# Ten small products of constants around the spreads of r on the y side

## The chip, the core and the metric

One core of a Trainium2 chip runs the kernel. The metric is device time in microseconds of one execution, as the median of several; lower is better. The engines are TensorE (PE, with its weight loads listed as PEld), VectorE (DVE), ScalarE (ACT), GpSimd (POOL) and SyncE (SP), whose queue issues most of the DMA transfers. Each engine runs its own instructions in order and meets the others through semaphores.

## What is computed

The reference is one inference step of a two-layer decoder for 256 prompt tokens and 64 sample tokens together, so T = 320, with a model width of 1024 and f32 throughout. What matters here is that a layer has four sublayers, and that each ends with an RMSNorm of its result y (the post norm), is added to the residual x, and is followed by an RMSNorm of the new x (the pre norm of the next sublayer):

```
def rmsnorm(x, g):
    y = x * rsqrt(mean(x * x, axis=-1) + EPS)
    return y * g

h = x + 0.5 * rmsnorm(swiglu(rmsnorm(x, n_f1_pre), ...), n_f1_post)       # stage 0
h = h + rmsnorm(mix(rmsnorm(h, n_mix_pre), ...), n_mix_post)               # stage 1
h = h + 0.5 * rmsnorm(swiglu(rmsnorm(h, n_f2_pre), ...), n_f2_post)        # stage 2
h = h + rmsnorm((p_emb @ w_ple_proj) * sigmoid(rmsnorm(h, n_ple_pre) @ w_ple_gate), n_ple_post)   # stage 3
```

## The kernel before

Activations lie with features on the 128 partitions and the 320 tokens in the free dimension, so x and y are eight tiles of 128x320. Weights stream through four slots in SBUF. For the feed-forward sublayers, the output projection and stage 3, each weight tile and each activation is split into a rounded high part and a rest (`slot_hi` by ScalarE at line 846, `slot_lo` by VectorE at 1141), and a product is the three passes hi x hi, hi x lo and lo x hi (lines 1650 to 1652, or 1658, 1659 and 1662 where the loop runs over u tile by tile). The input projections of the mixing sublayer are plain f32 products of u (1837 and 1641), two passes each.

A norm over features is a sum over partitions. It goes through TensorE in three steps, on the "y" side and on the "x" side alike:

- `mean` (line 1625): the squares, summed by GpSimd over seven tiles, and the last tile's squares are multiplied with a column of `mean_model`, a table that holds 1/1024 everywhere. It gives the mean square per token, as a column in PSUM.
- ScalarE takes the root (851), VectorE the reciprocal (1134): `r_col`, one number per token, tokens on partitions.
- `spread_of_r` (1634): three products of `r_col`, broadcast along the free dimension, with `identity` bring r back to a row of 320 tokens on all partitions (bank 6 for y, bank 7 for x). TensorE waits for `r_col` first; the last of the three releases VectorE.

On the y side VectorE then runs over the eight tiles: y times r (1194 or 1176), times gain plus x (1195 or 1179). ScalarE makes the next stage's u from each new x tile (830) and its square, and TensorE's first products of the next stage run over u tile by tile, each waiting for its tile. So between the last product of a stage and the first of the next, TensorE has only the means and the spread to do, and waits for the others. The exception is stage 2: there the means and the spread stand among the products of the per-layer embedding, which need no u. The x-side norms stand among products as well.

`mean_model` and `identity` are constants in SBUF (`early_table`). PSUM has eight banks; bank 2 holds a pair of feed-forward tiles, a mixing tile or a gate tile at other times. TensorE's order is the order in which its program is written out.

Of the kernel before, what the change touches and what calls it, by code (L numbers as in the profile page):

```python
# [14 lines left out]
P = 128  # L15
# [254 lines left out]
def build(nc, A, O, totals):  # L270
# [15 lines left out]
    def named(s, *key):  # L286
        return counts.mark(s, key)
# [5 lines left out]
    def wait_of(eng, s, *key):  # L293
        eng.wait_ge(s.sem, s.of(*key))

    with ctx:
# [5 lines left out]
        def place(name, shape, dt=F32, at=None):  # L302
            size = int(np.prod(shape[1:])) * (1 if dt == U8 else 4)
            size = -(-size // 32) * 32
            off = at
            if at is None:
                off = cursor[0]
                cursor[0] += size
            return nc.alloc_sbuf_tensor_at(name, list(shape), dt, offset=off)
# [21 lines left out]
        identity, mean_model, mean_head, rotate = (C[n] for n in ("identity", "mean_model", "mean_head", "rotate"))  # L331
# [42 lines left out]
        y = place("y", [P, KT, T])  # L374
# [77 lines left out]
        ps = ctx.enter_context(nc.psum_tensor("ps", [P, 8, 512], F32))  # L452
# [1147 lines left out]
        def _(pe):  # L1600
# [16 lines left out]
            def mean(L, side, stage, part):  # L1617
# [9 lines left out]
                if part == 1:  # L1627
                    ins.then_inc(*named(ms_ready, L, side, stage))

            def spread_of_r(L, side, stage):  # L1630

                wait_of(pe, r_col_ready, L, side, stage)
                for t, (a, m) in enumerate(TOK_TILES):
                    ins = pe.matmul(ps[:, R_BANK[side], a:a + m], r_col[:, t:t + 1].to_broadcast([P, P]),  # L1634
                                    identity[:, 0:m], start=True, stop=True, skip_group_check=True)
                ins.then_inc(*named(r_spread, L, side, stage))

            def product(bank, weights, rhs, last=None):
                n = len(rhs)
# [165 lines left out]
            def big(L, n):  # L1805
                return ps[:, 4 + n % 2, :]
# [15 lines left out]
            for L in counts.layers():  # L1822
# [10 lines left out]
                for c in range(KT):  # L1833
                    wait_of(pe, u_ready, L, 1, c)
                    for kind, i, k in tiles:
                        s = slots[SLOT_OF[L, kind, i]][:, :].rearrange("p (k n) -> p k n", k=KT)
                        ins = pe.matmul(ps[:, MIX_BANK[2 * i + k], 0:T], s[:, c, 128 * k:128 * k + 128], u[:, c, :],  # L1837
                                        start=(c == 0), stop=(c == KT - 1))
# [8 lines left out]
                for k in range(2):  # L1847
                    bank = auxa(L, f"p{k}")
# [9 lines left out]
                for src, name in ((k_pages[:, :, :], "kpages"),  # L1858
                                  (i_pages[:, :, :, :].rearrange("p n a d -> p n (a d)"), "ipages")):
                    for k in range(4):  # L1860
                        bank = auxa(L, f"{name}{k}")
# [8 lines left out]
                for name, src in (("kT", kv_tok), ("ikT", ik_tok)):  # L1870
                    bank = auxa(L, name)
# [3 lines left out]
                bank = auxd(L, "iwT")  # L1875
# [3 lines left out]
                bank = auxd(L, "iwrow")  # L1879
# [7 lines left out]
                n = BIG["idx"]  # L1887

                for kk, q0, order in ((256, 128, [(0, 0), (1, 0), (0, 2), (1, 2)]), (128, 0, [(0, 0), (1, 0)])):
                    for g, j in order:  # L1890
                        if n >= BIG["idx"] + 2:
                            wait(big_read_act, big_read_act.at(L, n - BIG["idx"] - 1))
                        bank = big(L, n)
# [6 lines left out]
                for pair in range(4):  # L1900
                    wait(big_read_act, big_read_act.at(L, n - BIG["idx"] - 1))
                    bank = big(L, n)
# [5 lines left out]
                bank = auxd(L, "score_s")  # L1908
                wait(auxd_read, auxd_read.at(L, AUXD["iwrow"] + 1))
                for pair in range(4):  # L1910
                    wait(big_read_act, big_read_act.at(L, 7 + pair))
                    ins = pe.matmul(bank[0:TS, 0:KEYS_S], iw_mask[:, pair, :], relu_s[:, pair, :],
                                    start=(pair == 0), stop=(pair == 3))
# [7 lines left out]
                n = BIG["levels"]  # L1921
# [27 lines left out]
                for t, (a, m) in enumerate(TOK_TILES):  # L1949
                    bank = auxa(L, f"key{t}")  # L1950
# [3 lines left out]
                for t in range(2):  # L1954
                    wait(auxa_read, auxa_read.at(L, AUXA[f"key{t}"] + 1))
                    bank = auxd(L, f"state{t}")
# [8 lines left out]
                for h in range(HG):  # L1965
                    bank = auxa(L, f"o{h}")
# [6 lines left out]
                    for b in range(SEQS):  # L1973
                        ins = pe.matmul(bank[:, TP + b * STEP:TP + (b + 1) * STEP], state[:, b, h, :],  # L1974
                                        hq[:, h, TP + b * STEP:TP + (b + 1) * STEP], start=False,
                                        stop=True, skip_group_check=True)
                    ins.then_inc(*once(auxa_done))
                feature_tile(L, "hgate", 1, 0)
                bank = auxd(L, "ms_o")
                for h in range(HG):  # L1980
                    wait(auxa_read, auxa_read.at(L, AUXA[f"o{h}"] + 1))
                    ins = pe.matmul(bank[32 * h:32 * h + 32, 0:T], mean_head[:, 0:32], scaled[1][:, h, :],
                                    start=True, stop=True)
# [3 lines left out]
                for h in range(HG):  # L1987
                    wait(v_own_ready, v_own_ready.at(L, h + 1))
                    for half in range(2):
                        bank = auxd(L, f"state_s{h}{'ab'[half]}")  # L1990
                        pe.matmul(bank, key_tok[0:TS, 2, h, :],  # L1991
                                  v_own[:, h % 2, 4 * half:4 * half + 4, :].rearrange("p b e -> p (b e)"),
                                  start=True, stop=True).then_inc(*once(auxd_done))

                wait(r_o_ready, r_o_ready.at(L, 1))
                for h in range(HG):
                    bank = auxd(L, f"r_o{h}")
                    pe.matmul(bank[:, 0:T], mean_head[32 * h:32 * h + 1, :], decay[1][32 * h:32 * h + 1, 0, :],
                              start=True, stop=True).then_inc(*once(auxd_done))
# [37 lines left out]
                for pair in range(4):  # L2037
                    n = BIG["att_s"] + pair
                    wait(big_read_dve, big_read_dve.at(L, BIGD_BEFORE(n - 1)))
                    wait(att_ready, att_ready.at(L, 2))  # L2040
                    bank = big(L, n)
# [12 lines left out]
                for k, (a, m) in enumerate(TOK_TILES):  # L2054
                    bank = auxa(L, f"pTs{k}")
                    for pair in range(4):
# [6 lines left out]
                bank = auxd(L, "pvs")  # L2063

                pe.matmul(bank, kv_tok[0:TS, 2, 128:256], probsT_s[0:TS, 2, :, :].rearrange("p n t -> p (n t)"),
                          start=True, stop=True, skip_group_check=True)
                for b in range(SEQS):
                    out = bank[:, 64 * b:64 * b + 64]
                    c = slice(64 * (b % 2), 64 * (b % 2) + 64)
                    for k in range(2):  # L2070
                        ins = pe.matmul(out, v_pages[:, 2 * b + k, :], probsT_s[:, k, b // 2, c],
                                        start=False, stop=True, skip_group_check=True)
# [130 lines left out]
```

## Time and profile before

| | |
|---|---|
| median of 3 runs | 1697.92 us (1694.33 to 1701.24) |
| the profiled execution | 1698.03 us |
| its span, first to last instruction | 1696.2 us |
| TensorE busy | 1597.2 us, 94% |
| VectorE, ScalarE, GpSimd busy | 886.5, 593.0, 498.2 us |
| mean granted clock of TensorE | 0.946 of full |

The profile is one execution. It lists busy time by engine, the span in 40 slices (with the TensorE clock that was granted, in tenths of full), the chain of work that ended last, and groups of instructions. The trace behind it can be asked for instructions in order of time, and for sums over stretches. The granted clock has two levels in it: 1.00 is 2.4 GHz and 0.50 is 1.2 GHz; a stretch with a number between has some of each.

### The profile page before, as it was taken

What the parts mean: (1) busy time and instruction counts of PE and PEld (TensorE: products, weight loads), DVE (VectorE), ACT (ScalarE), POOL (GpSimd) and SP (SyncE); (2) the same over time, 40 slices, a digit from 0 to 9 for tenths busy, and PEclk for the clock granted to TensorE, in tenths of its full rate; (3) what the DMA queues carried; (4) which work ended last, traced back from release to release, by engine and by line L of the source; (5) the groups of instructions that cost most, each with busy time, mean ns of one, the idle gap of its engine ahead of it and who ended that gap; (6) DMA issues with size and microseconds to landing.
All of it is one profiled execution on the core that took longest, in us unless ns stands there. A gap on an engine that the chain in (4) does not pass through costs nothing.

```text
span 1696.2 us, 23710 instructions
## 1 busy us (share of the span) xinstructions
PE 1597.2 (94%) x9796; PEld 1449.8 (85%) x9796; DVE 886.5 (52%) x1303; ACT 593.0 (35%) x832; POOL 498.2 (29%) x395
## 2 busy tenths in 40 slices
PE   7999999997988999999799999999979889999997
PEld 6999996666747999999799999866766589999996
DVE  4855323258454665534676553323674547555345
ACT  4433332221135533334653323321121545332353
POOL 1645101213311355410235540120143024544011
PEclk9999999999779999999989999999987789999998
DMA  8555464261024455455335545535401264554540
GB/s 227 142 150 140 133 160 136 74 160 50 26 81 108 117 150 149 126 168 178 100 96 149 149 123 150 145 105 119 134 26 31 75 149 114 149 150 140 160 134 31
DMA packets 375791, 207.98 MB, mean 123 GB/s; under 512 B 50426, under 2 KB 372900, under 8 KB 375556
## 3 DMA queue, kind: packets, MB, share of 16 engines
q1 hardware_dynamic: 373732, 199.13, 43.4%
q0 software_dynamic: 1664, 5.54, 1.2%
q8 instruction: 77, 1.26, 0.3%
q10 hardware_dynamic: 288, 1.81, 0.3%
q14 instruction: 30, 0.25, 0.0%
HBM read 199.60 MB, written 6.85 MB: 122 GB/s over the span
## 4 chain that ended last, share of the span: by engine, by line
PE 86%; DVE 7%; ACT 3%; issue 1%; DMA 1%; POOL 1%; SPq 0%; POOLq 0%; DVEq 0%
PE ps L1650 19%; PE ps L1651 18%; PE ps L1652 18%; PE ps L1641 12%; PE ps L1837 2%; PE ps L1658 2%; PE ps L1659 2%; PE ps L1662 2%; PE ps L1974 1%; PE ps L1625 1%; DVE slot_lo L1141 1%; PE ps L2009 1%; PE ps L1815 1%; PE ps L1634 1%; PE ps L1991 1%
## 5 line engine op out<-in xcount | busy, mean ns | idle before, releaser
L1141 DVE TENSOR_TENSOR slot_lo<-slot,slot_hi 128x2048 fp32r<-128x2048 f32 (+1 forms) x164 | 333.9, 2038 | 236.0 <-ACT slot_hi L846 236.0
L846 ACT ACTIVATE slot_hi<-slot 128x2048 fp32r<-128x2048 f32 (+1 forms) x164 | 280.2, 1709 | 397.7 <-DMA slot<-in_w_f_up 276.0
L1650 PE MATMUL ps<-u_hi,slot_hi 128*128 128x320 f32 x1344 | 419.0, 312 | 0.0
L1651 PE MATMUL ps<-u_lo,slot_hi 128*128 128x320 f32 x1344 | 414.2, 308 | 0.0
L1652 PE MATMUL ps<-u_hi,slot_lo 128*128 128x320 f32 x1344 | 413.4, 308 | 0.0
L706 POOL TENSOR_TENSOR hidden_tmp<-gate_out,up_out 128x320 f32<-128x320 f32 x88 | 225.6, 2563 | 275.5 <-ACT gate_out L911 275.2
L1652 PEld LDWEIGHTS ps<-u_hi,slot_lo 128*128 128x128 f32 x1344 | 252.4, 188 | 0.0
L1650 PEld LDWEIGHTS ps<-u_hi,slot_hi 128*128 128x128 f32 x1344 | 252.1, 188 | 0.0
L1651 PEld LDWEIGHTS ps<-u_lo,slot_hi 128*128 128x128 f32 x1344 | 251.9, 187 | 0.0
L1651 PE MATMUL ps<-hidden_lo,slot_hi 128*128 128x320 f32 x704 | 217.8, 309 | 0.0
L1652 PE MATMUL ps<-hidden_hi,slot_lo 128*128 128x320 f32 x704 | 217.8, 309 | 0.0
L1650 PE MATMUL ps<-hidden_hi,slot_hi 128*128 128x320 f32 x704 | 217.3, 309 | 0.0
L1208 DVE TENSOR_TENSOR gate_in<-ps,r_pre 128x320 f32<-128x320 f32 x88 | 43.1, 490 | 209.7 <-PE ps L1652 199.7
L1641 PE MATMUL ps<-u,slot 128*128 128x320 f32 x512 | 149.6, 454 | 0.0
L697 POOL TENSOR_TENSOR sumsq<-sumsq,sq 128x320 f32<-128x320 f32 x80 | 74.3, 929 | 232.0 <-ACT sq L868 196.2
L1641 PEld LDWEIGHTS ps<-u,slot 128*128 128x128 f32 x512 | 101.3, 200 | 43.6 <-issue 7.5
L1650 PEld LDWEIGHTS ps<-hidden_hi,slot_hi 128*128 128x128 f32 x704 | 132.4, 188 | 0.0
L1651 PEld LDWEIGHTS ps<-hidden_lo,slot_hi 128*128 128x128 f32 x704 | 132.2, 188 | 0.0
L1652 PEld LDWEIGHTS ps<-hidden_hi,slot_lo 128*128 128x128 f32 x704 | 132.0, 188 | 0.0
L697 POOL TENSOR_TENSOR sumsq<-sq 128x320 f32<-128x320 f32 x16 | 17.2, 1077 | 315.1 <-ACT sq L868 175.7
L1216 DVE TENSOR_TENSOR hidden_hi<-gate_out,up_out 128x320 fp32r<-128x320 f32 x88 | 102.8, 1168 | 3.9 <-ACT gate_out L911 3.9
L709 POOL TENSOR_TENSOR hidden_lo<-hidden_tmp,hidden_hi 128x320 fp32r<-128x320 f32 x88 | 76.9, 874 | 37.8 <-DVE hidden_hi L1216 37.8
(297 smaller groups left out, 2120.3 us busy)
## 6 DMA issues: line engine op xcount, KB each, us to landing
slot<-in_w_f_gate SPq DMA_DIRECT2D x88, 512.0 KB, 4.0
slot<-in_w_f_up SPq DMA_DIRECT2D x88, 512.0 KB, 5.3
slot<-in_w_f_down SPq DMA_DIRECT2D x64, 704.0 KB, 4.6
slot<-in_w_in SPq DMA_DIRECT2D x16, 1024.0 KB, 5.3
slot<-in_w_in SPq DMA_DIRECT2D x32, 256.0 KB, 4.3
slot<-in_w_ple_gate SPq DMA_DIRECT2D x8, 1024.0 KB, 5.2
state<-in_state_hgrn SPq DMA_DIRECT2D x8, 512.0 KB, 6.8
slot<-in_w_out SPq DMA_DIRECT2D x16, 256.0 KB, 4.3
```

Of the source, the lines that this page charges most:

```text
L697: pool.tensor_tensor(sumsq[:, 0:T], first, sq[:, j % 4 * T:j % 4 * T + T], ALU.add).then_inc(*named(square_added, L, side, stage, j))
L706: ch.add(pool.tensor_tensor(hidden_tmp[:, h, :], gate_out[:, h, :], up_out[:, h, :], ALU.mult))
L709: pool.tensor_tensor(hidden_lo[:, n, :], hidden_tmp[:, h, :], hidden_hi[:, n, :].bitcast(F32), ALU.subtract).then_inc(*named(hidden_ready, ...
L846: act.activation(hi_of(name), slots[SLOT_OF[name]][:, 0:size_of(name)], ACT.Copy).then_inc(*named(hi_ready, *name))
L1141: dve.tensor_tensor(lo_of(name), slots[SLOT_OF[name]][:, 0:size_of(name)], hi_of(name).bitcast(F32), ALU.subtract).then_inc(*named(lo_read ...
L1208: dve.tensor_tensor(gate_in[:, h, :], ps[:, bank, 0:T], r_pre[:, :], ALU.mult).then_inc(*named(gate_scaled, L, which, n))
L1216: dve.tensor_tensor(hidden_hi[:, n, :], gate_out[:, h, :], up_out[:, h, :], ALU.mult).then_inc(*named(hidden_hi_ready, L, which, n))
L1641: ins = pe.matmul(bank, weights(k), rhs[k], start=(k == 0), stop=(k == n - 1))
L1650: pe.matmul(bank, hi(k), rhs_hi[k], start=(k == 0), stop=False)
L1651: pe.matmul(bank, hi(k), rhs_lo[k], start=False, stop=False)
L1652: ins = pe.matmul(bank, lo(k), rhs_hi[k], start=False, stop=(k == n - 1))
L1658: pe.matmul(bank, hi(k), u_hi[:, k, :], start=(k == 0), stop=False)
```

## The change

A new helper `keep_going` issues n products of two constants: `mean_model` as the weights, the first 128 columns of `identity` as the moving operand, the result into columns 0 to 127 of PSUM bank 2, where nobody reads it. Around each spread of r on the y side at stages 0, 1 and 3, so at six places in the program, three such products stand ahead of the wait for `r_col` and seven behind the spread. They carry no semaphore. Stage 2 and the x side are as before, and so is every other engine's program.

```
             def spread_of_r(L, side, stage):
 
+                if side == "y" and stage != 2:
+                    keep_going(2, 3)
                 wait_of(pe, r_col_ready, L, side, stage)
                 for t, (a, m) in enumerate(TOK_TILES):
                     ins = pe.matmul(ps[:, R_BANK[side], a:a + m], r_col[:, t:t + 1].to_broadcast([P, P]),
                                     identity[:, 0:m], start=True, stop=True, skip_group_check=True)
                 ins.then_inc(*named(r_spread, L, side, stage))
+                if side == "y" and stage != 2:
+                    keep_going(2, 7)
 
+            def keep_going(bank, n):
+
+                for _ in range(n):
+                    pe.matmul(ps[:, bank, 0:P], mean_model[:, :], identity[:, :], start=True, stop=True)
```

On TensorE at stage 0 of layer 0, from the last product of the feed-forward sublayer to the first of the mixing sublayer, there stands before (`sumsq` and `sq` are the means' squares; an f32 product is one row here and two passes in a trace):

```order
L1652 MATMUL ps<-hidden_hi,slot_lo 128x320
L1625 MATMUL ps<-early_table,sumsq 128x1 x3
L1625 MATMUL ps<-early_table,sq 128x1 x3
L1634 MATMUL ps<-early_table,r_col 128x128 x2
L1634 MATMUL ps<-early_table,r_col 128x64
L1837 MATMUL ps<-u,slot_51 128x320 x2
```

and on the same engine at the same place of the changed kernel, whose lines are numbered higher:

```order
L1661 MATMUL ps<-hidden_hi,slot_lo 128x320
L1625 MATMUL ps<-early_table,sumsq 128x1 x3
L1625 MATMUL ps<-early_table,sq 128x1 x3
L1633 MATMUL ps<-early_table 128x128 x3
L1641 MATMUL ps<-early_table,r_col 128x128 x2
L1641 MATMUL ps<-early_table,r_col 128x64
L1633 MATMUL ps<-early_table 128x128 x7
L1846 MATMUL ps<-u,slot_51 128x320 x2
```

Nothing has changed places; the two rows of L1633 are new. At stage 1 the rows are the same but for the neighbours, the output projection ahead and the feed-forward products over u behind. On TensorE at stage 1 of layer 0, before:

```order
L1652 MATMUL ps<-mixed_hi,slot_lo 128x320
L1625 MATMUL ps<-early_table,sumsq 128x1 x3
L1625 MATMUL ps<-early_table,sq 128x1 x3
L1634 MATMUL ps<-early_table,r_col 128x128 x2
L1634 MATMUL ps<-early_table,r_col 128x64
L1658 MATMUL ps<-u_hi,slot_hi 128x320
```

and in the changed kernel:

```order
L1661 MATMUL ps<-mixed_hi,slot_lo 128x320
L1625 MATMUL ps<-early_table,sumsq 128x1 x3
L1625 MATMUL ps<-early_table,sq 128x1 x3
L1633 MATMUL ps<-early_table 128x128 x3
L1641 MATMUL ps<-early_table,r_col 128x128 x2
L1641 MATMUL ps<-early_table,r_col 128x64
L1633 MATMUL ps<-early_table 128x128 x7
L1667 MATMUL ps<-u_hi,slot_hi 128x320
```

Here too the ten are added and nothing is moved.

## Rows read from the trace of the kernel before

**Rows 1.** The page: span; TensorE's busy time, share, instructions; granted clock in 40 slices.
```profile
span 1696.2 us, 23710 instructions
...
PE 1597.2 (94%) x9796; PEld 1449.8 (85%) x9796; DVE 886.5 (52%) x1303; ACT 593.0 (35%) x832; POOL 498.2 (29%) x395
...
PEclk9999999999779999999989999999987789999998
```
**Rows 2.** In order of time (start, length, engine, line, passes, idle before): six y-side spreads.
```profile
259.60 0.88 PE L1634 MATMUL ps<-early_table,r_col 128*128 128x128 f32 x6 [0.99 <-DVE r_col L1134]
...
558.81 0.88 PE L1634 MATMUL ps<-early_table,r_col 128*128 128x128 f32 x6 [1.26 <-DVE r_col L1134]
...
850.96 1.54 PE L1634 MATMUL ps<-early_table,r_col 128*128 128x128 f32 x6 [0.56 <-DVE r_col L1134]
...
1092.88 1.12 PE L1634 MATMUL ps<-early_table,r_col 128*128 128x128 f32 x6 [0.63 <-DVE r_col L1134]
...
1394.96 1.54 PE L1634 MATMUL ps<-early_table,r_col 128*128 128x128 f32 x6 [1.26 <-DVE r_col L1134]
...
1680.11 1.24 PE L1634 MATMUL ps<-early_table,r_col 128*128 128x128 f32 x6 [0.56 <-DVE r_col L1134]
```
**Rows 3.** Stretches (length, busy of PE, PEld, DVE, ACT, POOL, clock, DMA): stage 0, layer 0.
```profile
260.52:262.34 1.82, 0.00 (x1) 0.03 (x1) 1.75 (x4) 0.71 (x2) 0.00 (x0) 0.50 0.83 251
262.34:267.34 5.00, 5.00 (x10) 3.24 (x11) 4.86 (x10) 4.07 (x10) 2.99 (x4) 0.50 0.00 0
267.34:282.28 14.94, 14.94 (x59) 10.59 (x57) 1.96 (x4) 2.59 (x6) 2.24 (x3) 1.00 0.39 92
```
**Rows 4.** Chain that ended last (start, length, line, pieces): products behind stage 0, layer 0.
```profile
262.34 19.95 PE ps L1837 x64
```
**Rows 5.** Stretches, columns as in rows 3: stage 1, layer 0.
```profile
559.72:561.52 1.80, 0.00 (x1) 0.03 (x1) 1.69 (x4) 0.67 (x2) 0.00 (x0) 0.82 0.54 127
561.52:567.72 6.20, 6.20 (x23) 6.20 (x24) 5.93 (x13) 5.17 (x14) 2.61 (x3) 0.50 0.00 0
```
**Rows 6.** In order of time: first passes on u tiles 0, 2, 3, and two u_hi.
```profile
561.52 0.60 PE L1658 MATMUL ps<-u_hi,slot_hi 128*128 128x320 f32 x1 [1.83 <-ACT u_hi L830]
...
563.64 0.53 ACT L830 ACTIVATE u_hi<-ps,gains 128x320 fp32r<-128x320 f32 x1 [0.49 <-DVE ps L1179]
...
565.09 0.53 ACT L830 ACTIVATE u_hi<-ps,gains 128x320 fp32r<-128x320 f32 x1 [0.27 <-DVE ps L1179]
...
567.91 0.31 PE L1658 MATMUL ps<-u_hi,slot_hi 128*128 128x320 f32 x1
...
569.67 0.30 PE L1658 MATMUL ps<-u_hi,slot_hi 128*128 128x320 f32 x1
```
**Rows 7.** Stretches, columns as in rows 3: the other places.
```profile
839.05:847.68 8.63, 0.00 (x1) 0.00 (x0) 7.11 (x10) 4.85 (x11) 3.73 (x4) 0.80 0.45 122
...
854.34:857.85 3.51, 3.51 (x13) 3.51 (x14) 3.31 (x8) 2.81 (x8) 1.00 (x2) 0.50 0.02 5
...
1095.85:1100.20 4.35, 4.35 (x8) 2.83 (x9) 4.21 (x9) 3.45 (x9) 2.43 (x3) 0.50 0.02 6
...
1391.60:1394.96 3.36, 1.57 (x15) 1.40 (x13) 2.38 (x2) 1.80 (x4) 0.00 (x0) 0.82 0.54 160
...
1398.34:1403.98 5.64, 5.64 (x21) 5.64 (x22) 5.41 (x12) 4.62 (x13) 2.56 (x3) 0.50 0.00 0
...
1681.38:1690.00 8.62, 6.90 (x24) 3.59 (x24) 7.76 (x17) 1.55 (x3) 0.00 (x0) 0.50 0.00 0
```
**Rows 8.** Stretches, columns as in rows 3: elsewhere, with TensorE at full clock.
```profile
410.00:428.00 18.00, 13.50 (x105) 11.98 (x106) 16.80 (x25) 6.21 (x6) 11.00 (x15) 1.00 0.00 1
801.00:804.00 3.00, 3.00 (x26) 3.00 (x25) 0.92 (x3) 1.14 (x3) 0.00 (x0) 1.00 0.93 321
301.99:307.76 5.77, 5.12 (x35) 3.99 (x36) 3.61 (x8) 3.71 (x7) 5.53 (x14) 1.00 0.00 0
```

## Prediction

> **What bounds the kernel now.** I read the page first: TensorE (PE) is busy for 1597.2 of 1696.2 us, so work taken from it shortens the run nearly one for one. The slices of the granted clock show 9 almost everywhere and 7 or 8 in five of forty [rows 1]. The profiled run took 1698.03 us for its span of 1696.2, 1.83 us around it; the median of the three runs is 1697.92, so a sum made against the profiled run can be read against the median too. A second list, of the six spreads of r on the y side that the change touches (stages 0, 1 and 3 in each of two layers), shows PE idle ahead of each, 0.56 to 1.26 us, until VectorE has r_col [rows 2]. Then I cut the time around these places into stretches. What the reader is to see is the clock in them: it falls to 0.50, the 1.2 GHz level, at or near every one, and the first products of the next stage run at that level.
>
> At stage 0 of layer 0 the clock is 0.50 from 260.52 on, PE waits 1.82 us for the first u, and then works 5.00 us without idle at 0.50 before it is back at 1.00 [rows 3]. At stage 1 of layer 0 it works 6.20 us so [rows 5]. The other places: 4.35 us at stage 0 of layer 1, 5.64 at stage 1 of layer 1, 3.51 at stage 3 of layer 0; behind stage 3 of layer 1 the rest of the program runs at 0.50 [rows 7].
>
> Does the low clock cost time there, or is PE waiting for u anyway? Behind stage 0 the 64 passes of L1837 take 19.95 us in one piece on the chain that ends last [rows 4]: PE is what ends last. Behind stage 1, ScalarE makes one u_hi in 1.45 us (563.64 to 565.09), while PE needs 1.76 us for the 12 passes of one u at full clock (567.91 to 569.67) and 3.2 at half (561.52 to 567.91 for two) [rows 6]. So PE ends last at either level, and what the clock costs is on the path.
>
> **The price of a product.** Each of the ten is 128x128 by 128 columns in plain f32 and runs as two passes. Lower bound by columns: of the 19.95 us that 64 passes of L1837 take, 5.00 were at half the clock and did 2.50 us of work, so all 64 at full would take 17.45, 0.27 us each, 0.54 at half [rows 3, 4]. Such a pass has 320 columns; 128/320 of it, twice, gives 0.22 us a product at full and 0.43 at half. Upper bound: the spread itself, three such products of which one is half as wide, lasts 0.88 us at full and 1.54 at half [rows 2], a third of which is 0.29 and 0.51. In a row of products only the starts count, so I take the lower one and keep both. Three products: 0.65 us (up to 0.88) at full, 1.3 (up to 1.54) at half. Seven: 1.5 (up to 2.05) at full, 3.0 (up to 3.6) at half.
>
> **Ahead of the spread.** Three products stand between the means and the wait for r_col. The cover is the idle time in [rows 2]: 0.99, 1.26, 0.56 us in layer 0 and 0.63, 1.26, 0.56 in layer 1. At full clock they fit within about 0.1 us; by the upper price up to 0.3 us of the spread's start is lost at the three narrow places. At stage 3 of layer 0 the clock is already low, since PE has been without work for 8.63 us [rows 7], and three products cost 1.3 us against 0.56 of cover: the spread starts 0.7 us late, and with it everything that hangs on it.
>
> **Behind the spread.** Seven products queue ahead of the first pass that reads u. VectorE is released by the spread's last pass, so it is not held up. The cover is the 1.8 us in which PE waits for u [rows 3, 5], plus about 0.2 in which the spread's last pass drains. At full clock 1.5 us fit; the upper price is 0.05 too long. At half, 3.0 us are 1.0 too long (1.6 by the upper price), and that is paid by the first passes on u. Behind the last spread of the program the passes on x are 24 in 8.62 us with 1.7 idle [rows 7], paced by VectorE, so a late first pass is made up before the end: 0 there, with 0.3 either way. Nothing else waits for the ten: bank 2 has been read by then, SP's loads wait for earlier tiles, and the products read constants alone.
>
> **What the clock gives back.** Five pieces, by rows at either level.
> - Stage 0, layer 0: 5.00 us of passes at half the clock, worth 2.50 at full: 2.5 us.
> - Stage 0, layer 1: 4.35 us the same way, 2.15, and the spread of 1.12 us back to 0.88 [rows 2]: 2.4 us.
> - Stage 1, layer 0: 24 passes in 6.39 us (561.52 to 567.91) against 2 x 1.76 [rows 6]: 2.85; I count 2.7, as the first u_lo is only just in time.
> - Stage 1, layer 1: here the clock fell inside the stretch 1391.60 to 1394.96 (mean 0.82) [rows 7], about when the first product could start, so the ten can't hold it there, only bring it back sooner. In the five places it came back 3.5 to 6.2 us after PE had begun to work without idle [rows 3, 5, 7]; with the products this work begins at 1394.96 - 1.26 = 1393.7 [rows 2] instead of 1398.34, and the clock is back between 1397.2 and 1399.9. 5.64 us at half are worth 5.64 x (1 - 1.76/3.2) = 2.55; I take off 0.4 for products that still stand ahead of u. 2.2 us, bounds 0.9 to 2.6.
> - Stage 3, layer 0: the same case. 3.51 us at half are worth 1.6 at most; less the 0.7 of the late spread, 0.9 us, bounds -0.9 (a loss) to 0.9.
>
> Sum: 2.5 + 2.4 + 2.7 + 2.2 + 0.9 + 0 = 10.7 us. I take off 0.7 for the upper price at the places with narrow cover: 10.0 us, and 1698.03 - 10.0 = 1688.0. In other executions the falls lie otherwise (stage 1's lay behind its spread in layer 0 and ahead of it in layer 1), which moves the terms by about 1 us each, not the sum by much.
>
> Why I expect the clock to hold: spreads that stand among other work keep it. Around the spread of stage 2 on the y side (802.4), which the change leaves alone, PE is busy for all of 3.00 us at 1.00. Better, from 410 to 428 PE has work in short batches with 4.5 of 18 us idle between them, and the clock is 1.00 throughout [rows 8]. That is about what the ten would make of the 5 us between the last full product and the first u: near 3 us of spread and products, with gaps under 1 us.
>
> **Rivals.** First, part of it only: the means ahead of the first product give PE little to do, and if the clock falls by them in stage 0 too, each place is like stage 1 of layer 1, or the gain is lost later in the mixing stage, where PE waits for VectorE. Losing the two terms of stage 0 leaves 5 us: 1693. For it speaks that the fall lay ahead of the products in two of five places; against it that in layer 0 the fall at stage 0 came as late as 260.52, behind the whole spread [rows 3].
>
> Second, the other side: the ten don't count as work for the clock, which falls as before. Then the seven run at half and stand 1.0 us (1.6) ahead of the first u at five places, and the three make the spread late by 0.3 us at one place and 0.7 at another: 5 x 1.0 + 1.0 = 6 us slower, 1704; by the upper price 9 us, 1707. It decides at the point where seven products take longer than the 2.0 us of cover, that is with a clock at half. Against it: the passes in [rows 8] at 302 to 308 are nearly all transposes by the same identity table, and the clock is 1.00.
> The Trainium skill ("TensorE: Matmul & The Clock Gate", Part 4: PE-mode transpose) says that transposes don't count as PE work for the clock in the way matmuls do; were products with the identity counted likewise, this rival's 1704 would come out. The trace does not agree for transposes here, at clock 1.00 through 5.77 us of them with work on either side; so the page adds little to the chance.
>
> Third, the change does not do what it says, as the cover hides all ten and the low clock is bound elsewhere: 1698. The 64 passes on the chain in one piece speak against it.
>
> **How the numbers follow.** The forecast, 1684 to 1691, has 0.57, 0.50 of it under 1689.4; the partial case, 1691 to 1696, 0.27; no effect, 1696 to 1699, 0.07; the slower side, 1699 to 1708, 0.09. Half a per cent is 8.5 us, about what a measurement of this kernel can tell from no change, so faster by more means under 1689.4: 0.50. Slower by more, over 1706.4, is the upper price of the second rival: 0.04. Within: 0.46. The range 1683 to 1697 leaves out the slower side, part of no effect and a tail below.
>
> **What would show it.** In the profile after: the clock 1.00 from the mean to the first passes on u at both stages 0 and at stage 1 of layer 0; L1837's 64 passes (another line number there) in 17.4 us instead of 19.95; the idle ahead of the spread nearly gone but its start no later against the mean; the first pass on u no later behind the spread than 2.0 us. At stage 3 of layer 0 the spread should be late by some 0.7 us and the clock back earlier against the first u. The prediction is wrong if the clock still falls at stage 0 with the ten in place, if the first u pass waits behind the seven, or if the gain at 280 us is gone again at 560.

## The result, and the profile after

| | before | after |
|---|---|---|
| median of five executions | 1697.92 us (1694.33 to 1701.24) | 1687.07 us (1685.67 to 1687.97) |
| the profiled execution | 1698.03 us | 1685.67 us |
| its span | 1696.2 us | 1683.9 us |
| mean granted clock | 0.946 | 0.958 |

The ratio is 0.9931, with a 95% interval of 0.9918 to 0.9944 (the quotient of the two medians is 0.9936): the change makes the kernel faster by 0.7%, 10.85 us by the medians. The profiled executions are 12.36 us apart, 1.5 us more than these medians. One execution among those reported below, of the kernel "ahead only", took 2377.67 us at a mean granted clock of 0.605 and is left out of its ratio. The page of the kernel after, three lines that answer to [rows 1]:

```profile
span 1683.9 us, 23950 instructions
...
PE 1597.3 (95%) x9916; PEld 1453.6 (86%) x9916; DVE 886.8 (53%) x1303; ACT 594.0 (35%) x832; POOL 499.9 (30%) x395
...
PEclk9999999999778999999999999999997699999998
```

TensorE has 120 passes more, two for each of the 60 products, and is as long busy as before: what the products add in busy time, faster passes on u take away. The clock's low slices in the middle of the layers remain.

TensorE at stage 0 of layer 0 in order of time (start, length, engine, line, tile, passes, idle time before), to be held against the first spread in [rows 2]. In the kernel after, line 1633 is the ten products, 1641 the spread, 1846 the products of u (1837 before). The first pass on u before:

```profile
262.34 0.87 PE L1837 MATMUL ps<-u,slot 128*128 128x320 f32 x1 [1.85 <-ACT u L830]
```

And after, from the second mean on:

```profile
257.02 0.83 PE L1625 MATMUL ps<-early_table,sq 128*128 128x1 f32 x6
257.71 0.91 PE L1633 MATMUL ps<-early_table 128*128 128x128 f32 x6
258.84 0.88 PE L1641 MATMUL ps<-early_table,r_col 128*128 128x128 f32 x6 [0.22 <-DVE r_col L1134]
259.56 1.78 PE L1633 MATMUL ps<-early_table 128*128 128x128 f32 x14
261.57 1.31 PE L1846 MATMUL ps<-u,slot 128*128 128x320 f32 x4 [0.24 <-ACT u L830]
```

Both idle times are nearly filled: 0.99 us became 0.22, and the 1.85 us ahead of the first pass on u became 0.24. That TensorE still waits 0.22 and 0.24 us shows that neither three nor seven products were too many here. The first pass on u stands 261.57 - 258.84 = 2.73 us behind the spread's start; before it was 262.34 - 259.60 = 2.74 [rows 2, 3]. Nothing was pushed back. The same place as stretches (columns as in rows 3), with stage 1 of layer 0 in the last row:

```profile
257.65:258.84 1.19, 0.97 (x9) 0.78 (x8) 0.18 (x1) 0.26 (x1) 0.00 (x0) 1.00 0.73 163
259.80:261.60 1.80, 1.56 (x15) 1.40 (x14) 1.73 (x4) 0.73 (x2) 0.00 (x0) 1.00 0.83 252
261.60:279.20 17.60, 17.60 (x68) 12.53 (x68) 6.82 (x13) 6.67 (x15) 5.26 (x6) 1.00 0.27 62
559.40:574.00 14.60, 14.60 (x100) 14.59 (x101) 12.21 (x23) 10.50 (x24) 5.28 (x6) 1.00 0.00 1
```

The clock reads 1.00 where it read 0.50 in [rows 3] and [rows 5]. On the chain of waits, the piece that answers to [rows 4]:

```profile
261.57 17.46 PE ps L1846 x64
```

19.95 us became 17.46 us for the same 64 passes.

Now all six places. The time from the start of one spread of r to the start of the next is a ruler that needs no model, since spreads occur on both sides at each stage. Each interval runs from a y-side spread to the next x-side spread, except that stage 3 has the interval ahead of its spread too, where the three products stand; starts are from the traces, in us, of the one profiled execution.

| place | before | after | difference | forecast |
|---|---|---|---|---|
| stage 0, layer 0 | 24.89 | 22.41 | -2.48 | -2.5 |
| stage 0, layer 1 | 24.80 | 22.41 | -2.39 | -2.4 |
| stage 1, layer 0 | 24.57 | 21.79 | -2.78 | -2.7 |
| stage 1, layer 1 | 24.99 | 21.79 | -3.20 | -2.2 |
| stage 3, layer 0: ahead, behind | 23.29, 23.94 | 24.01, 22.67 | +0.72, -1.27 | +0.7, -1.6 |
| stage 3, layer 1: ahead, to the end | 15.87, 16.10 | 15.92, 15.80 | +0.05, -0.30 | 0 |
| sum | | | -11.65 | -10.7 |

Of the other intervals, all the stretches between agree within 0.01 us, except the start of the program (41.27 to 40.51) and the mixing stage (274.31 to 275.38 in layer 0, 277.28 to 276.29 in layer 1). They give the other 0.7 us of the 12.3. The mixing stage alone varies by more between executions of one kernel: a second profile of the changed kernel has 276.29 and 274.27 for it. In that second profile the six places sum to -10.30 instead of -11.65, mostly because stages 1 and 3 of layer 0 gain 0.67 and 0.82 us less.

### The profile page after: what moved, and what is told of

The parts are those of the page before. It is cut to its first block, busy times and chain, and to the rows that moved or that the text cites. A ratio compares the mean times of both kernels' runs of the same rounds, so it can differ in the third digit from the quotient of the medians.

```text
span 1683.9 us, 23950 instructions
## 1 busy us (share of the span) xinstructions
PE 1597.3 (95%) x9916; PEld 1453.6 (86%) x9916; DVE 886.8 (53%) x1303; ACT 594.0 (35%) x832; POOL 499.9 (30%) x395
## 4 chain that ended last, share of the span: by engine, by line
PE 87%; DVE 6%; ACT 3%; issue 1%; DMA 1%; POOL 1%; SPq 0%; POOLq 0%; DVEq 0%
PE ps L1659 19%; PE ps L1660 19%; PE ps L1661 19%; PE ps L1650 12%; PE ps L1846 2%; PE ps L1667 2%; PE ps L1671 2%; PE ps L1668 2%; PE ps L1983 1%; PE ps L1625 1%; DVE slot_lo L1141 1%; PE ps L2018 1%; PE ps L1824 1%; PE ps L1943 1%; PE ps L1641 1%
```

## The experiments

The theory: the products fill the time in which TensorE waits around the spread, so the clock doesn't fall, and the next stage's first passes run at full speed. What could stand in its place: that occupying the engine is enough, whatever the product is; that products with the identity don't count; that one of the two groups does all of it; or that more of them is better. In the diffs, the products are those of `keep_going`. The intervals are the ruler above, one execution each; a ratio is against the kernel before timed beside that kernel on the same chip, with a 95% interval.

| kernel | median us | ratio | stage 0, layers 0, 1 | stage 1, layers 0, 1 | stage 3, layer 0 | mixing, layers 0, 1 |
|---|---|---|---|---|---|---|
| before | 1697.92 | 1 | 24.89, 24.80 | 24.57, 24.99 | 23.29 + 23.94 | 274.31, 277.28 |
| after | 1687.07 | 0.9931 | 22.41, 22.41 | 21.79, 21.79 | 24.01 + 22.67 | 275.38, 276.29 |
| one column | 1704.03 | 1.0024 | 26.77, 25.28 | 25.60, 25.59 | 23.87 + 25.41 | 274.29, 277.29 |
| transposes | 1687.20 | 0.9923 | 22.41, 22.41 | 22.46, 21.79 | 23.89 + 22.68 | 277.24, 275.40 |
| ahead only | 1695.31 | 0.9971 | 24.11, 25.37 | 24.97, 23.27 | 24.00 + 24.92 | 274.39, 274.30 |
| behind only | 1689.14 | 0.9937 | 23.59, 22.41 | 24.05, 23.94 | 23.30 + 23.27 | 275.33, 274.45 |
| fourteen behind | 1696.29 | 0.9994 | 23.50, 23.50 | 24.81, 22.92 | 24.01 + 24.92 | 277.60, 275.18 |
| heads | 1694.56 | 0.9983 | 22.41, 22.41 | 22.44, 21.80 | 24.02 + 23.43 | 280.13, 277.73 |
| scores | 1707.24 | 1.0057 | 22.41, 22.41 | 21.79, 21.79 | 24.00 + 22.66 | 287.33, 286.53 |
| the change again | 1685.83 | 0.9922 | 22.42, 22.41 | 22.46, 21.80 | 24.01 + 23.49 | 276.29, 274.27 |
| more places | 1681.24 | 0.9910 | 22.41, 22.41 | 21.79, 21.77 | 22.64 + 22.67 | 274.36, 273.80 |
| more places again | 1681.92 | 0.9905 | 22.42, 22.41 | 21.81, 21.77 | 22.52 + 22.66 | 274.77, 273.51 |
| a third gap | 1680.75 | 0.9893 | 22.42, 22.42 | 21.80, 21.80 | 22.14 + 22.82 | 272.97, 270.43 |

### The same products, one column wide

```
-                    pe.matmul(ps[:, bank, 0:P], mean_model[:, :], identity[:, :], start=True, stop=True)
+                    pe.matmul(ps[:, bank, 0:1], mean_model[:, :], identity[:, 0:1], start=True, stop=True)
```

> The same ten instructions at each place, with a moving operand of one column instead of 128, so about the same weight loads and the same count, but next to no array work. Theory (array work in the gap keeps the clock at 2.4 GHz): the clock falls at the six places as in the kernel before, 24.9 us from spread to spread at stage 0 instead of 22.4, and the ten passes themselves are in the way at stage 3 by 0.7 to 2 us; 1698 to 1702 in all. Rival (any instruction that keeps TensorE from going idle does it): as with the change, 1687.

Measured: 1704.03 us (1702.65 to 1705.08), ratio 1.0024 (1.0015 to 1.0034): slower than the kernel before, and 2 us above the upper end of what was expected. Stage 0 of layer 0 in order of time, then as stretches (columns as in rows 3):

```profile
257.13 0.81 PE L1633 MATMUL ps<-early_table 128*128 128x1 f32 x6
258.26 1.54 PE L1641 MATMUL ps<-early_table,r_col 128*128 128x128 f32 x6 [0.32 <-DVE r_col L1134]
259.59 3.09 PE L1633 MATMUL ps<-early_table 128*128 128x1 f32 x14
262.55 1.95 PE L1846 MATMUL ps<-u,slot 128*128 128x320 f32 x3
```

```profile
255.50:262.50 7.00, 6.68 (x41) 6.54 (x40) 2.73 (x7) 2.52 (x7) 0.00 (x0) 0.68 0.52 145
262.50:268.20 5.70, 5.70 (x12) 3.74 (x13) 5.52 (x11) 4.68 (x11) 4.23 (x5) 0.50 0.00 0
```

TensorE is listed busy for 6.68 of 7.00 us, with one wait of 0.32, and the clock falls all the same, inside the first stretch; the spread already runs at half (1.54 us against 0.88). In this profile the clock fell so at all six places. The number of instructions, their order and the weight loads are those of the change, so these are not what holds the clock. The result also shows the second rival's price at work: the passes at half the clock are in the way, and the first pass on u stands 262.55 - 258.26 = 4.29 us behind the spread instead of 2.73.

### Transposes in place of the products

```
-                for _ in range(n):
-                    pe.matmul(ps[:, bank, 0:P], mean_model[:, :], identity[:, :], start=True, stop=True)
+                for _ in range(2 * n):
+                    pe.transpose(ps[:, bank, 0:P], mean_model[:, :], identity[:, :])
```

> Six transposes ahead of and fourteen behind each spread, one pass each, in place of three and seven products of two passes: the same number of passes. Theory (a transpose's pass is array work like a product's): 1687, the clock at 1.00 through stages 0 and 1. Rival, by the Trainium skill (TensorE: Matmul & The Clock Gate, Part 4: PE-mode transpose), that transposes don't count as work for the clock: it falls as before, 1698 to 1702.

Measured: 1687.20 us (1685.52 to 1688.03), ratio 0.9923 (0.9906 to 0.9939), the time of the change. A transpose is one pass where the f32 product is two, so twice as many were issued. Stage 0 of layer 0 as a stretch (columns as in rows 3); the second group of transposes lies in it:

```profile
259.00:275.00 16.00, 15.40 (x71) 11.31 (x70) 8.77 (x17) 7.37 (x16) 5.26 (x6) 1.00 0.33 91
```

The clock is 1.00 throughout. In stage 1 of layer 0 it fell for 3.4 us and the interval was 22.46; the second execution of the change itself has 22.46 there too, so the transposes are not needed to explain it.

### One group without the other

The kernel "ahead only" drops the seven, "behind only" drops the three:

```
                 ins.then_inc(*named(r_spread, L, side, stage))
-                if side == "y" and stage != 2:
-                    keep_going(2, 7)
```

> Only the three products ahead of the wait for r_col, none behind the spread. Theory (work anywhere in the gap counts, and the longest empty piece decides): stage 1, whose longer idle is ahead of the spread, keeps most of its 2.8 to 3.2 us a layer; stage 0 keeps about half of 2.4, as 1.8 us without work stay behind the spread; stage 3 of layer 0 loses 0.7 by the late spread and gains nothing: 5 to 7 us faster than before, 1691 to 1693. Rival (the seven behind do it all): no gain and the 0.7 lost, 1698 to 1699.

```
-                if side == "y" and stage != 2:
-                    keep_going(2, 3)
                 wait_of(pe, r_col_ready, L, side, stage)
```

> Only the seven products behind the spread. Theory: the clock still falls at some places ahead of the spread, above all at stage 1 with its 2 us without products there, but comes back sooner; stage 3 loses nothing by a late spread: 7 to 10 us faster than before, 1688 to 1691. Rival (the three ahead do it all): no gain, and the seven at half clock in front of u, 1698 to 1703.

Measured: ahead only 1695.31 us (its other executions 1690.04 to 1697.04), ratio 0.9971 (0.9960 to 0.9981); behind only 1689.14 us (1688.73 to 1691.22), ratio 0.9937 (0.9920 to 0.9953). Ahead only, stage 0 of layer 0, in order of time and as stretches:

```profile
258.62 0.88 PE L1641 MATMUL ps<-early_table,r_col 128*128 128x128 f32 x6 [0.21 <-DVE r_col L1134]
261.35 1.57 PE L1844 MATMUL ps<-u,slot 128*128 128x320 f32 x4 [1.85 <-ACT u L830]
```

```profile
258.60:262.28 3.68, 1.81 (x10) 1.46 (x11) 2.64 (x6) 1.57 (x4) 0.00 (x0) 1.00 0.67 208
262.28:265.69 3.41, 3.41 (x8) 2.24 (x7) 3.31 (x7) 2.79 (x7) 2.54 (x3) 0.50 0.00 0
```

With the gap ahead filled and the 1.85 us behind left open, the clock falls 0.9 us after TensorE has begun on u. Behind only, the same place:

```profile
259.21 0.88 PE L1639 MATMUL ps<-early_table,r_col 128*128 128x128 f32 x6 [0.99 <-DVE r_col L1134]
259.92 3.08 PE L1633 MATMUL ps<-early_table 128*128 128x128 f32 x14
262.80 1.62 PE L1844 MATMUL ps<-u,slot 128*128 128x320 f32 x4
```

Here the clock falls as the seven begin. They take 3.08 us instead of 1.78, and the first pass on u is 3.59 us behind the spread, 0.86 late. The place still gains 1.30 us (24.89 to 23.59): the clock is back at 263.56, 0.76 us behind the first pass on u, where before it was back 5.00 us behind it [rows 3]. So the seven carry most of the change and, at this place, pay even where they don't hold the clock; with the three in place they ran at full clock there (at stage 0 of layer 1 the seven alone held it: 22.41). Against the kernel before that was timed beside them (1699.02) ahead only gains 3.71 us, less than expected, and behind only 9.88, as expected. Neither holds the clock at every place.

### Fourteen behind instead of seven

```
-                    keep_going(2, 7)
+                    keep_going(2, 14)
```

> Three products ahead of each spread as in the change, fourteen behind it instead of seven. Theory (products cost nothing only as far as the wait for u covers them): fourteen take 3.05 us at full clock against some 2.0 of cover, so the first passes on u come 1.0 to 1.1 us later at stages 0 and 1 of both layers with the clock still at 1.00, 22.4 to 23.5 us from spread to spread at stage 0 and 21.8 to 22.9 at stage 1, and about 1.5 at stage 3 of layer 0: 5 to 6 us slower than the change, 1692 to 1693. Rival (u is late in any case, the products are free): 1687.

Measured: 1696.29 us, ratio 0.9994 (0.9982 to 1.0007). That is 3 us later than expected. At both stages 0, where the clock holds, the price is as expected: 23.50 instead of 22.41, so seven products too many cost 1.09 us a place. But there were losses that the expectation did not have: at stage 1 of layer 0 the interval is 24.81 instead of 21.79, of which 1.1 were expected, and behind stage 3 of layer 0 it is 24.92 instead of 22.67, where 1.5 were. The first in order of time:

```profile
556.36 0.72 PE L1625 MATMUL ps<-early_table,sumsq 128*128 128x1 f32 x6
558.39 1.41 PE L1625 MATMUL ps<-early_table,sq 128*128 128x1 f32 x6 [1.31 <-ACT sq L868]
559.67 1.63 PE L1633 MATMUL ps<-early_table 128*128 128x128 f32 x6
```

The clock fell at 558.46, ahead of all seventeen products, behind a wait of 1.31 us between the two means. The products can't act on that wait, as they stand behind it; they then run at half the clock.

### More work for the clock: within the mixing stage

After the change the largest stretches at half the clock lie in the mixing stage, so two kernels put products there. "Heads" adds two per head among the 128x8 products with the state; "scores" adds 22 a layer around the attention scores:

```
                                         stop=True, skip_group_check=True)
+                        if b in (2, 5):
+                            keep_going(4, 1)
                     ins.then_inc(*once(auxa_done))
```

> The change, and two products in the midst of each head's eight products of 8 columns in the mixing stage, where TensorE is busy without idle but at 0.50 for 17 us. These have no idle time that covers them: 8 x 0.22 = 1.8 us a layer at full clock, 3.4 at half. Theory (work for the array keeps the clock, even where TensorE is busy with narrow products): the stretch takes 17 / 2 + 1.8 instead of 17 us, 5 to 7 us a layer faster, 1673 to 1677. Rival (the clock falls there for another reason than little work): 1.8 to 3.4 us a layer slower, 1691 to 1694.

```
+                keep_going(1, 6)
                 wait(r_o_ready, r_o_ready.at(L, 1))
...
                               start=True, stop=True).then_inc(*once(auxd_done))
+                    keep_going(1, 2)
...
                         ins.then_inc(*once(big_done))
+                        if t:
+                            keep_going(1, 1)
...
                     ins.then_inc(*once(big_done))
+                    keep_going(1, 1)
```

> The change, and twenty-two products a layer around the scores of the attention: six ahead of the spread of the heads' r, two behind each of its four products, one behind each of the four score steps of the second token tile and of the four sample pairs. The clock is at 0.50 there for 20 to 24 us. Theory: held at full, these steps take 5 to 9 us a layer less, bounded by VectorE's reductions between them, less 2 to 3 us for products without cover: 1675 to 1683. Rival (the clock falls in spite of them, products of 64 rows and of one row being most of what runs): the products at half cost up to 6 us a layer, 1690 to 1699.

Both missed. Heads: 1694.56 us, ratio 0.9983 (0.9972 to 0.9995), which is slower than the change and at the rival's end. Scores: 1707.24 us, ratio 1.0057 (1.0037 to 1.0077), slower than the kernel before and 8 us beyond its rival. The stretch with the heads, in the kernel after and then in "heads" (columns as in rows 3):

```profile
436.00:460.00 24.00, 24.00 (x112) 21.21 (x111) 9.20 (x24) 4.35 (x9) 7.65 (x4) 0.65 0.15 45
```

```profile
436.00:460.00 24.00, 24.00 (x119) 21.70 (x118) 9.20 (x28) 2.30 (x6) 5.74 (x3) 0.67 0.14 45
```

TensorE is without idle in both, and the clock is about the same: the products find no gap to fill and hold nothing. From the first pass of each to the pass behind it, the eight products take 4.01 us in either layer; the mixing stage is 4.75 us longer in layer 0 (275.38 to 280.13) and 1.44 in layer 1, where two executions of the change differ by 2.02. In "scores" TensorE is without idle in the low stretch too. Its passes there are not narrow: 100 of the 124 are 64 to 320 columns wide, on operands of 64 partitions instead of 128. The stretch, and a piece of it in order of time:

```profile
483.30:510.60 27.30, 27.30 (x124) 17.34 (x123) 9.05 (x41) 8.21 (x34) 0.00 (x0) 0.50 0.20 55
```

```profile
486.72 1.48 PE L2020 MATMUL ps<-kT,q 64*128 64x256 f32 x3
488.13 0.79 PE L1633 MATMUL ps<-early_table 128*128 128x128 f32 x2
488.86 1.65 PE L2020 MATMUL ps<-kT,q 64*128 64x256 f32 x3
```

The mixing stage grew by 11.95 us in layer 0 (275.38 to 287.33) and by 10.24 in layer 1. Of these, the 22 products themselves are 9.91 and 9.89 us, from the first pass of each group to the pass behind it: a single product between others costs 0.72 us at half the clock there, not the 0.43 of one in a row. The rest was not traced further.

### Two further gaps, where there is idle time

```
                 weigh(0, 1)
+                keep_going(4, 16)
 
                 wait_of(pe, attended, L, "all")
...
+                if L + 1 < LAYERS:
+                    wait_of(pe, gate_scaled, L, "ple", 2)
+                    keep_going(2, 30)
                 mean(L, "y", 3, 0)
```

> The change, and products at two more kinds of place: sixteen ahead of the output projection, in both layers, where TensorE waits 4.4 us for the attention's results and the clock then falls; and thirty ahead of the means of stage 3 in layer 0, where it waits 8.6 us and the clock is at 0.50 from there to the spread. Theory: the output projection's first 5 to 6 us run at full clock, 2.3 us a layer; at stage 3 the means take 1.4 us instead of 2.7, the spread 0.9 instead of 1.4, and it is not late: 2 us. 1680 to 1682. Rival (at the output projection DMA and VectorE's split set the pace, since the next r_col stands behind a slot_lo there): 1685.

Measured: 1681.24 us (1679.76 to 1685.41), ratio 0.9910 (0.9885 to 0.9935), as expected in sum. The stretch at the end of attention, in the kernel after and then in this one:

```profile
513.00:530.00 17.00, 12.57 (x70) 11.43 (x70) 8.70 (x9) 5.70 (x6) 0.00 (x0) 0.80 0.39 87
```

```profile
513.00:530.00 17.00, 16.25 (x115) 14.26 (x116) 10.10 (x11) 7.07 (x9) 0.00 (x0) 1.00 0.27 70
```

Here TensorE did wait, for 4.43 of 17 us; filled, the clock holds. How much that gives is less clear than the clock: 2.3 us a layer were expected, and the mixing stage is 1.02 and 2.49 us shorter than in the first profile of the change, 1.93 and 0.47 than in the second. At stage 3 of layer 0 the clock falls only at 843.61, under the three products, instead of at 839.07, ahead of the means, so the means run at full clock, and the interval ahead of the spread falls from 24.01 to 22.64. That is 1.37 us of the 2 expected, as the spread still runs at half (1.38 us, where 0.9 was expected).

Then the change, this kernel again, and this kernel with 12 more products ahead of the second group of attention weights ("a third gap") were timed side by side:

```
                 feature_tile(L, "hgate", 1, 1)
+                keep_going(0, 12)
                 wait(normed, normed.at(L, SOFT[1]))
```

> The change once more, to be timed beside the next two on the same chip: 1686 to 1688.

> The kernel of more_places once more, beside the change: products ahead of the output projection in both layers and ahead of the means of stage 3 in layer 0 too. By the sums of the earlier traces (output projection and what stands with it, stage 3's means and spread) 4 to 7 us under the change: 1680 to 1683. Rival (the difference seen before was chance): 1686 to 1688.

> The kernel of more_places with twelve more products in each layer where TensorE waits 2.9 us for the first probabilities (ahead of their transposes); the clock falls there, at 505.69, and comes back at 509.10 in its trace. Theory: 3.4 us at half hold about 2 us of work of TensorE on the chain and the rest waits of ScalarE's, so 1 us a layer: 1678 to 1680. Rival (the chain there is ScalarE's and VectorE's, or the twelve come in front of the transposes): as more_again or 1 us a layer slower.

Measured: 1685.83 us (1685.06 to 1687.90) for the change, 1681.92 (1681.21 to 1685.57) for the two further gaps, 1680.75 (1675.21 to 1685.65) with the third; ratios 0.9922 (0.9910 to 0.9934), 0.9905 (0.9891 to 0.9920), 0.9893 (0.9872 to 0.9914). By the medians the two gaps give 3.91 us over the change, though the slowest of their five executions reaches the range of the change. The last has the lowest median of all kernels that ran, 0.75 us above what was expected. Its lead over the kernel with two gaps lies inside the intervals, so the third gap's worth stays open.

The second profile of the change shows a thing that the first one had not. Stage 1 of layer 0 in order of time:

```profile
555.50 0.83 PE L1625 MATMUL ps<-early_table,sq 128*128 128x1 f32 x6 [0.57 <-ACT sq L868]
556.19 1.52 PE L1633 MATMUL ps<-early_table 128*128 128x128 f32 x6
557.59 1.54 PE L1641 MATMUL ps<-early_table,r_col 128*128 128x128 f32 x6
558.93 2.18 PE L1633 MATMUL ps<-early_table 128*128 128x128 f32 x14
560.97 0.39 PE L1667 MATMUL ps<-u_hi,slot_hi 128*128 128x320 f32 x1
```

The clock fell at 556.33, just as the three began, and was back at 559.74, before the first pass on u. The spread runs at half (1.54 us), the first pass on u comes 3.38 us behind its start instead of 2.72, and the interval is 22.46 instead of 21.79. So at stage 1 the clock does fall in some executions of the changed kernel; what the ten then do is to bring it back before u.

## Why the prediction came out as it did

**The sign and the size.** Forecast 1688.0 us, measured 1687.07, inside the 1683 to 1697 of the range and inside the likeliest case. By the places, 10.7 us were expected and 11.65 found in the profiled execution; by the medians the gain is 10.85, and 13.93 where the change was timed again (1699.76 to 1685.83). In the second profile the places give 10.30. That the sum came so close is in part luck: 0.7 us were taken off that were not due, the term of stage 1 of layer 1 was too small and that of stage 3 of layer 0 too large, and how far each is off changes with the execution.

**Stage 0, and stage 1 of layer 0: as forecast.** -2.48, -2.39 and -2.78 against -2.5, -2.4 and -2.7. (For stage 1 the rows give 6.39 - 2 x 1.76 = 2.87, not 2.85; 2.7 was counted.) The step from "64 passes in 19.95 us, of them 5.00 us at half" to 17.45 us was met by 17.46. These terms rest on one argument, that passes on u and not u itself end last, and the trace after bears it out: TensorE stays without idle behind the first u at full clock too (14.60 of 14.60 us at stage 1).

**Stage 1 of layer 1: the step that failed.** The prediction saw the clock fall inside the stretch that ends at the spread [rows 7] and concluded that "the ten can't hold it there, only bring it back sooner", with 2.2 us. In the execution after, it did not fall there at all:

```profile
1384.69 0.91 PE L1633 MATMUL ps<-early_table 128*128 128x128 f32 x6
1386.09 0.88 PE L1641 MATMUL ps<-early_table,r_col 128*128 128x128 f32 x6 [0.48 <-DVE r_col L1134]
1386.81 1.78 PE L1633 MATMUL ps<-early_table 128*128 128x128 f32 x14
1388.80 0.38 PE L1667 MATMUL ps<-u_hi,slot_hi 128*128 128x320 f32 x1 [0.22 <-ACT u_hi L830]
```

The gain was 3.20 us, above the bound of 2.6. Two parts make it: 5.64 us of passes worth 2.54 (the prediction has 2.55), from which the 0.4 for products in the way was not due; and the spread itself, which at full clock lets the first pass on u come 2.71 us behind its start instead of 3.38 [rows 2, 7], another 0.67. The prediction had counted such a gain of the spread at stage 0 of layer 1 (1.12 to 0.88) but not here. 2.54 + 0.67 = 3.21. The mechanism of the failed step exists, though: the second execution of the change shows it at stage 1 of layer 0. What failed was to size the term by the moment of a fall in one execution; it should have been 2.5 to 3.2, by whether the clock falls there. The prediction did say that falls lie otherwise in other executions and move a term by about 1 us, which is the size of this miss, but its bounds of 0.9 to 2.6 left no room for it.

**Stage 3 of layer 0: the right parts, one of them too large by 0.3.** TensorE in order of time there:

```profile
845.31 1.63 PE L1633 MATMUL ps<-early_table 128*128 128x128 f32 x6
846.73 1.38 PE L1641 MATMUL ps<-early_table,r_col 128*128 128x128 f32 x6
847.90 2.46 PE L1633 MATMUL ps<-early_table 128*128 128x128 f32 x14
850.12 0.39 PE L1667 MATMUL ps<-u_hi,slot_hi 128*128 128x320 f32 x1
```

The three at half the clock stand in the way, there is no idle time left ahead of the spread, and it is 0.72 us late (forecast 0.7). The seven bring the clock back at 849.31, and the first pass on u is 3.39 us behind the spread, as before (3.38). The passes on u then gain 1.58 us up to the last u (from 15.13 us behind the first pass to 13.55), where 1.6 was forecast; but the weight loads of the next group of products come 0.30 us after the last ones, which the trace puts down to issue, and the next spread of r starts 5.73 us behind the last u instead of 5.43. So 1.27 of the 1.6 reached the next spread: net -0.55, not -0.9. In the second execution the interval behind is 23.49 and the place loses 0.27: the forecast's bounds of -0.9 to 0.9 were the better statement.

**The price of a product.** The lower of the two prices held. In "fourteen behind" 28 passes last 3.34 us where 14 last 1.78: 1.56 / 7 = 0.22 us each, at full clock. The 0.7 us taken off for the upper price were therefore not due; that and stage 1 of layer 1 are most of what the forecast fell short by, in the profiled execution.

**The rivals.** "Part of it only" is what "behind only" and "ahead only" do on purpose, and the change itself in single places: it lost 0.67 at stage 1 of layer 0 in one of two profiles. "The ten don't count": one-column products show that rival at work, with 1704.03 us where it had 1704. The match is better in sum than by place: against the kernel timed beside them they are 5.0 us slower, where the rival had 6, and the five places lose 0.5 to 2.1 us each instead of 1.0 to 1.7. The rival's sum also leaves out stage 0 of layer 1, where three products at half, 1.3 us, exceed the cover of 0.63 by 0.7. For products 128 columns wide it is wrong, and for transposes as well. The Trainium skill ("TensorE: Matmul & The Clock Gate", Part 4: PE-mode transpose) says that they don't count as PE work for the clock in the same way; 20 of them a place gave 1687.20 us and a clock of 1.00 where the products gave 1687.07, so this case does not bear it out for f32 transposes. "No effect" needed the low clock to be off the path; the chain's piece of 17.46 us against 19.95 rules it out.

**What stays open.** Why the clock falls at stage 1 in some executions of kernels with all ten and not in others. Where it fell, the wait between the two means was 0.57 us (the change again), 0.60 (transposes), 0.93 (heads) and 1.31 (fourteen behind); where it held, it was mostly 0.32 to 0.52, but 0.60 in one case (more places). In all, nine profiles have three products or more ahead of the spread and seven or more behind it, the transposes among them. In these the clock held at all 18 of the stages 0 and at 14 of the 18 stages 1; the four falls are all in layer 0. No run varied the wait between the means by itself.

## What to carry to other kernels

Where the passes behind a short wait are what ends last, cut the trace around that wait and read the granted clock there: at stages 0 and 1, 4 to 6 us of passes at half the clock cost 2.4 to 3.2 us a place here, which constant products in the idle time can win back. Count the idle time first and fill no more than that: ten products a place gave 0.7%, and products put where TensorE had no idle time only lengthened the run. Size a term over where the clock could fall, since that moves from one execution to the next.

## What the runs showed of the hardware that was not expected

- A busy TensorE did not always hold its clock. With one-column passes it was busy for 6.68 of 7.00 us around the spread, and the clock fell. Around the heads, with 128x8 products with the state, it was busy for 24.00 of 24.00 us at a mean of 0.65. In "scores" it was busy for 27.30 of 27.30 us at 0.50, with 100 of 124 passes 64 to 320 columns wide on operands of 64 partitions; so the clock stayed low not with narrow passes alone.
- Products that come too late don't help at once: at stage 0 of layer 0, the seven behind a spread whose gap ahead was left open ran at half, 3.08 us instead of 1.78, and still saved 1.30 us at that place.
